# Copying the second half of each head's transposed attention weights by ScalarE

**Trace summary.** One profiled execution on the slowest core, in us unless ns is written; L12 is line 12 of the kernel. 1 busy time (PEld: TensorE's weight loads), 2 busy tenths in 40 slices (PEclk: granted clock), 3 DMA queues, 4 the chain that ended last, 5 costly groups with the idle time before them and its releaser, 6 DMA issues.

```text
span 441.0 us, 8323 instructions; the slowest of 8 cores (434.0 to 441.0 us)
## 1 busy us (share of the span) xinstructions
PE 423.2 (96%) x3627; PEld 393.2 (89%) x3627; DVE 203.1 (46%) x391; ACT 88.4 (20%) x187; POOL 33.8 (8%) x68
## 2 busy tenths in 40 slices
PE   8799999999998999899999999999999999999992
PEld 8676677999988999779997999997999999999992
DVE  0354559897882944684591473317550000000025
ACT  1232258131113330133013320004000000000004
POOL 0000000000002000533330000203000000000000
PEclk9699999999998999999999999999999999999998
DMA  7999952709866986606999999999953999999001
GB/s 214 330 336 281 328 182 58 233 1 272 299 195 166 351 289 261 258 14 240 293 337 311 318 336 345 333 345 337 336 198 117 326 325 321 328 337 346 1 0 52
DMA packets 16421, 109.70 MB, mean 249 GB/s; under 512 B 3736, under 2 KB 6496, under 8 KB 9856
## 3 DMA queue, kind: packets, MB, share of 16 engines
q1 hardware_dynamic: 14352, 102.77, 70.2%
q0 software_dynamic: 976, 4.85, 3.5%
q10 hardware_dynamic: 1056, 1.54, 1.0%
HBM read 107.37 MB, written 1.75 MB: 247 GB/s over the span
## 4 chain that ended last, share of the span: by engine, by line
PE 85%; DVE 6%; DMA 5%; ACT 2%; issue 1%; DVEq 0%; ACTq 0%
PE ps L1183 28%; PE ps L1382 17%; PE ps L1071 10%; PE ps L1394 9%; PE ps L1153 7%; DMA slot<-in_ada 3%; DMA ct<-in_c 3%; PE ps L1058 2%; PE ps L1359 2%; PE ps L1235 2%; PE ps L1222 1%; DVE slot L765 1%; DVE adasum L765 1%; PE ps L1326 1%; PE ps L1079 1%; PE ps L1038 1%
## 5 line engine op out<-in xcount | busy, mean ns | idle before, releaser
L1183 PE MATMUL ps<-hown,slot 128*128 128x136 f32 (+2 forms) x704 | 85.3, 282 | 0.0
L1183 PEld LDWEIGHTS ps<-hown,slot 128*128 128x128 f32 x704 | 84.2, 191 | 0.5 <-issue 0.4
L1382 PE MATMUL ps<-h,slot 128*128 128x136 f32 x640 | 75.9, 279 | 0.0
L1382 PEld LDWEIGHTS ps<-h,slot 128*128 128x128 f32 x640 | 74.9, 190 | 0.2 <-issue 0.2
L984 DVE TENSOR_TENSOR ff<-ps,sil 128x272 f32<-128x272 f32 x11 | 4.9, 441 | 93.6 <-PE ps L1382 84.9
L1394 PE MATMUL ps<-ff,slot 128*128 128x136 f32 x352 | 42.6, 279 | 0.0
L1394 PEld LDWEIGHTS ps<-ff,slot 128*128 128x128 f32 x352 | 41.6, 190 | 0.0
L1153 PE MATMUL ps<-wvhi,hhi 128*128 128x260 f32 x128 | 36.7, 287 | 0.0
L765 DVE SCALAR_TENSOR_TENSOR slot<-slot,ct 128x512 f32<-128x512 f32 x49 | 36.5, 744 | 0.0
L765 DVE SCALAR_TENSOR_TENSOR adasum<-slot,ct,adasum 128x512 f32<-128x512 f32 x49 | 36.5, 744 | 0.0
L1153 PE MATMUL ps<-wvhi,hlo 128*128 128x260 f32 x128 | 36.3, 283 | 0.0
(11 more groups left out here) (227 smaller groups left out, 533.9 us busy)
## 6 DMA issues: line engine op xcount, KB each, us to landing
slot<-in_gu SPq DMA_DIRECT2D x11, 2048.0 KB, 19.5
slot<-in_ada SPq DMA_DIRECT2D x8, 2048.0 KB, 11.4
slot<-in_g SPq DMA_DIRECT2D x6, 2048.0 KB, 9.9
slot<-in_dn SPq DMA_DIRECT2D x11, 1024.0 KB, 16.7
slab<-in_ada SPq DMA_DIRECT2D x4, 2048.0 KB, 14.1
slot<-in_cv SPq DMA_DIRECT2D x3, 2048.0 KB, 11.6
slot<-in_br SPq DMA_DIRECT2D x3, 2048.0 KB, 16.5
hx<-in_x SPq DMA_DIRECT2D x8, 516.0 KB, 17.7
```

The costliest lines, as they stand in the source:

```text
L1183: m = mm(o, w[:, k, t * P:(t + 1) * P], x[:, k, :], start=k == 0, stop=k == depth - 1)
L1382: m = mm(ps[:, b, (t % 2) * N:(t % 2 + 1) * N], w[:, k, t * P:(t + 1) * P], h2[:, k, :], start=k == 0, stop=k == KD - 1)
```

**Starting point.**

| | before |
|---|---|
| median of 3 runs, us | 442.31 (441.92 to 442.67) |
| profiled execution, us | 442.81 |
| its span on the slowest core (core 4), us | 441.0 |
| spans of the 8 cores, us | 434.0 to 441.0 |
| TensorE busy (share of the span) | 423.2 us (96%) |
| VectorE busy | 203.1 us (46%) |
| ScalarE busy | 88.4 us (20%) |
| chain that ended last | TensorE 85%, VectorE 6%, DMA 5%, ScalarE 2% |

**Reference program.**

```
s = einsum('bqhd,bkhd->bhqk', q, k) * HEAD_DIM ** -0.5
s = s + dq - dk                      # sums of log forget values
p = softmax(where(k_pos <= q_pos, s, -inf))
att = einsum('bhqk,bkhd->bqhd', p, v)
```

**Patch.** ScalarE copies bank 5 (the second half) of every head to `pt`, ahead of the exponential of head h + 2 in its list. VectorE keeps the copy of bank 4.

```diff
@@ ScalarE
+            def weights_t_high(h):
+                act.wait_ge(s["tr_done"], 2 * h + 2)
+                if h >= 2:
+                    act.wait_ge(s["o_done"], h // 2)
+                A.copy(pt[h % 2][:, 4:8, :].rearrange("p a b -> p (a b)"), bank(5)).then_inc(s["pt_high"], 1)
+
             for h in range(H):
+                weights_t_high(h)
                 if h + 2 < H:
                     exp(h + 2)
                 if h >= 2 and h % 2 == 0:
                     attended(h // 2 - 1)
@@ VectorE
-            def weights_t(h):
-                for i, done in enumerate(("pt_low", "pt_high")):
-                    dve.wait_ge(s["tr_done"], 2 * h + i + 1)
-                    if h >= 2:
-                        dve.wait_ge(s["o_done"], h // 2)
-                    V.tensor_copy(pt[h % 2][:, 4 * i:4 * i + 4, :].rearrange("p a b -> p (a b)"), bank(4 + i)).then_inc(s[done], 1)
+            def weights_t_low(h):
+                dve.wait_ge(s["tr_done"], 2 * h + 1)
+                if h >= 2:
+                    dve.wait_ge(s["o_done"], h // 2)
+                V.tensor_copy(pt[h % 2][:, 0:4, :].rearrange("p a b -> p (a b)"), bank(4)).then_inc(s["pt_low"], 1)
             for h in range(H):
-                weights_t(h)
+                weights_t_low(h)
                 if h + 1 < H:
                     normalise(h + 1)
                 if h + 2 < H:
                     scores_max(h + 2)
```

**Predicted.** TensorE was taken to set the end, so loop delays reach it whole. Two pairs lose 0.9 us together, the first gains perhaps 0.1, the last has a gate product between: +0.8 us, 443.1 us, range 442.3 to 444.2.

**Outcome.** About level: a run takes 0.37% more time than it did.

The changed kernel took 444.39 us (median of 41 runs), the kernel before 442.94 us (median of 42 runs beside them). The ratio is 1.0037 with a 95% interval of 1.0024 to 1.0050, so the change costs about 1.6 us (1.1 to 2.2). Medians and ratio differ a little because the ratio leaves disturbed runs out.

The account below looks back on a forecast made before the run.

Parts of the forecast that it names:

- The main cause: Attention loop: the odd head's copy on ScalarE stands behind the next head's exponential, delaying the product with the values some 0.85 us.
- The copy's price: ScalarE's added copy of 512 elements a partition: about 0.62 us, from its rows for 1024 and 128 elements, 1.11 and 0.26.
- The sum of a steady pair: Loop, from the second pair: TensorE gains 0.36 us at the transposes, loses some 0.85 at the product, about 0.45 net.
- the first pair: First pair of heads in the loop: no attended copy ahead and a longer wait to win back, perhaps 0.1 us gained.
- The rival: Loop: product does not wait for ScalarE, all three pairs' waits shorten, some 1.3 us, 441.0 us; faster by over 0.2%: 0.08.

**Why the prediction was nearly right on the steady pairs and wrong on the first.**

The prediction was 443.1 us with a range of 442.3 to 444.2; 444.39 us lies outside it. It forecast 0.8 us more, with a chance of 0.47 for "within 0.2%" and 0.45 for "slower by over 0.2%"; the measured ratio of 1.0037 (1.0024 to 1.0050) is about 1.6 us more, slower by 0.24 to 0.50%.

**The main cause was forecast.** Attention heads are worked in pairs, and TensorE's product of a pair with the values needs the transposed weights of its odd head. The change put the copy of the second half of those on ScalarE, where it stands behind the exponential of the next head (and, from the second pair on, behind the copy of the attended values too). Each of the first three products therefore started about 0.47 us later than before: 6.78 in place of 6.31 us after head 0's transposes, then 14.52 in place of 13.58, then 22.25 in place of 20.84. That makes 1.41 us in the loop (the time from the start of head 0's transposes to that of head 6's), and the rest of the kernel took the same 239.2 us as before. With the odd heads' copies put ahead of the exponential, all copies still on ScalarE, the loop fell from 24.15 to 22.66 us (before: 22.74) and the total to 1.0015 (0.9999 to 1.0031) of before.

**The copy's price.** It was put at 0.62 us from two other ScalarE rows; it took 0.58 to 0.60 us. The Trainium skill, page "VectorE: DVE Perf Modes", section "The TRN2 errata", has 172 cycles and one per element for a ScalarE operation from PSUM to SBUF at 1.2 GHz. By that an estimate for 512 elements is 0.57 us. The trace agrees to within 0.03 us: it has 0.58 to 0.60.

**The sum of a steady pair.** From the second pair on, the forecast was a gain of 0.36 us at the odd head's transposes, which no longer wait for VectorE, and a loss of 0.85 us at the product. That is 0.49 us net, rounded there to "about 0.45". Measured in the second pair: these transposes start 2.39 us after the even head's in place of 2.90, a gain of 0.51; the product follows them after 3.45 us in place of 2.47, a loss of 0.98. Net 0.47 us. The whole wait of 0.36 us ahead of the transposes went, as forecast. Gain and loss both come out some 0.14 us larger because the transposes now start 0.16 us ahead of the recorded end of the scores (190.15 against 190.31). From that end to the product 3.31 us were forecast and 3.29 measured, so this mechanism was right in its parts.

**The step that failed is the first pair:** "The first has no attended copy ahead and a longer wait to win back, perhaps 0.1 us gained." It lost 0.47 us. The prediction took the longer wait of about 1 us there for time that VectorE's freed 0.6 us would shorten. But the wait ended with head 1's normalisation, which GpSimd's work blocks: it took 1.53 us before and 2.12 us after, against 0.75 us elsewhere, and ended at the same point, 3.78 us after head 0's transposes. So nothing was won, and the loss behind the exponential stood alone. That it is as large as a steady pair's net is a coincidence: there 0.51 us are won and 0.98 lost. The normalisation's 1.53 us stood in the trace of before, and the prediction did not ask for their cause. With GpSimd held back until head 1 was normalised, in the changed kernel, the normalisation took 0.75 us and the first product started 5.95 us after head 0's transposes in place of 6.78. Nor would the first pair have gained without the block: with the same hold in both kernels, the changed one was still 0.40 us later at the first product (5.95 against 5.55). Head 2's maximum then waits 0.45 us for TensorE's scores, so its exponential starts only 0.06 us earlier than in the kernel before (4.12 against 4.18 us), and the copy stands behind it.

The Trainium skill, page "SBUF — State Buffer", section "Who interferes with whom", says that VectorE's `tensor_scalar` can take the port pair it shares with GpSimd, as an exclusive lock that fully blocks the other engine, and that `tensor_reduce` never contends on trn2. The trace agrees on both: the normalisation took 2.12 us beside GpSimd's work and 0.75 us with it held away, while the maximum behind it took 1.21 us beside GpSimd's next addition and 1.22 us elsewhere. Which engine gives way does not follow from the starts of the records alone: the blocked normalisation's record starts at 180.75, ahead of the addition's at 181.01.

**The size.** In the loop the change costs 1.41 us where 0.8 was forecast, and 0.57 of the missing 0.61 us is the first pair's term. The total's interval holds 1.41 us. Of the 1.29 us between 443.1 and 444.39 us about half is the base: the 442.31 us that the forecast started from was a median of three runs, and 42 runs gave 442.94 us. Either miss alone would have stayed inside the range, at about 443.7 us (443.1 + 0.57, or 442.94 + 0.8); together they leave it.

**The rival,** 441.0 us with all freed time of VectorE reaching TensorE, did not come about. Its mechanism exists, though: with only the even heads' copies on ScalarE, where no product waits for it, the kernel took 0.9979 (0.9961 to 0.9996) of before. Its loop was 0.44 us shorter than before. With only the odd heads' copies there it took 1.0053 (1.0034 to 1.0073), and its loop was 0.43 us longer than with all copies on ScalarE.

**Not settled.** The total with the copy ahead of the exponential is nominally 0.7 us above before while its loop is 0.08 us shorter; the interval reaches down to 0.9999. The stretch after the loop is unchanged, and the start of the loop differs by up to 7 us among cores. Averaged over all eight cores and over the runs that enter the ratio, the spans are 437.35 us against 437.32 of before, so no loss shows there either. The 0.7 us is taken for noise ahead of the loop; that is not shown.

**What to carry to other kernels.**

Before an operation goes to an idler engine, look at what stands ahead of it in that engine's list at the moment when its consumer needs it: here a copy of 0.6 us arrived about 1 us late on an engine that was 20% busy. Judge each use by itself; the same copy was free for even heads and cost the whole loss for odd ones. And when a freed engine's next operation is longer than its like elsewhere, find out why first: a block that ends at a fixed moment gives no time back for starting earlier.

**What the runs showed of the hardware.**

- A normalisation on VectorE (128x1024, SBUF to SBUF, 0.75 us alone) took 2.12 us by its record in the changed kernel, when it began while GpSimd was issuing a DMA (180.35 to 180.91) and GpSimd's addition followed at 181.01 for 1.30 us. VectorE's record began ahead of that addition and still ended 0.56 us behind it. An addition does this without a DMA issue ahead of it: in the kernel before with GpSimd held until head 1 was normalised, a normalisation and an addition of 1.00 us both began at 184.88, and the normalisation took 1.56 us and again ended 0.56 us behind.
- The block works the other way too. In the kernel before, a GpSimd subtraction of 128x128 that began 0.20 us after a normalisation took 0.87 us, while the normalisation kept its 0.75, and its like that met none took 0.45 us:

```profile
185.43 0.75 DVE L859 TENSOR_SCALAR prob<-prob,rowinv 128x1024 f32<-128x1024 f32 x1
...
185.63 0.87 POOL L441 TENSOR_TENSOR pooled<-pw,pext 128x128 f32<-128x128 f32 x1
...
187.43 0.45 POOL L441 TENSOR_TENSOR pooled<-pw,pext 128x128 f32<-128x128 f32 x1
```

- Copies from PSUM on VectorE (0.67 to 0.69 us for 128x512) kept their length beside GpSimd's work.
- The loop's length repeated to within 0.03 us over the eight cores of each run, while the start of the loop differed by 7 us. A change of 0.1 us was plain there and lost in the total.
